# Bias of a gated unit's mixed products: eight one-row products replaced by two full ones

### Which function is being tuned?

```python
B_WIDTH, B_GROUPS, CHUNK = 512, 4, 128      # SEQ = 256: two chunks
B_GROUP_CH = B_WIDTH // B_GROUPS            # 128 channels per group

def spatial_gating(u, v, ln_g, ln_b, w_s, b_s):
    u = jax.nn.gelu(u)
    v = layer_norm(jax.nn.gelu(v), ln_g, ln_b)
    vc = v.reshape(b, s // CHUNK, CHUNK, B_GROUPS, B_GROUP_CH)
    w = jnp.where(tril[None], w_s, 0.0)
    mixed = jnp.einsum('gts,bnsgc->bntgc', w, vc) + jnp.swapaxes(b_s, 0, 1)[None, None, :, :, None]
    return u * mixed.reshape(b, s, B_WIDTH)
```

### What does the change do?

In each bank, one product comes first: the full 128 x 128 ones with the bias tile, whose 256 columns of two groups are read twice (once for each chunk) by a broadcast, over all 512 columns. It opens the accumulation. The bias tile holds the values in its row 0 and zeros in the 127 rows below. The four mixed products then add to it, and the eight one-row products are gone.

```diff
                     for i in range(2):
+                        mm(pe, acc[:, i, :].rearrange("p (g n t) -> p g n t", g=2, n=2), R("ones"),
+                           R("gmlp_bs", 2 * i * P, 2 * i * P + 2 * P).rearrange("p (g t) -> p g t", g=2).unsqueeze(2)
+                           .broadcast_to([P, 2, 2, P]), True, False)
                         for g in (2 * i, 2 * i + 1):
                             for n in range(2):
-                                o = acc[:, i, (g % 2) * S + n * P:(g % 2) * S + n * P + P]
-                                mm(pe, o, big[:, 16 * S + n * 512 + g * P:16 * S + n * 512 + g * P + P],
-                                   wsT[:, g * P:g * P + P], True, False)
-                                ins = mm(pe, o, R("ones", rows=slice(0, 1)), R("gmlp_bs", g * P, g * P + P, slice(0, 1)), False, True)
+                                ins = mm(pe, acc[:, i, (g % 2) * S + n * P:(g % 2) * S + n * P + P],
+                                         big[:, 16 * S + n * 512 + g * P:16 * S + n * 512 + g * P + P],
+                                         wsT[:, g * P:g * P + P], False, True)
                         ins.then_inc(gmlp_full, 1)
```

### What did one profiled run look like?

How to read it: one execution, slowest core, us unless ns; L and a number is a source line. 1 busy time by engine, 2 the same in 40 slices (tenths; PEclk the granted TensorE clock), 3 DMA queues, 4 the chain that set the end, 5 groups by cost and what they waited for, 6 DMA issues and landing times.

```text
span 2467.7 us, 30592 instructions
## 1 busy us (share of the span) xinstructions
PE 2343.7 (95%) x12016; PEld 1540.6 (62%) x12016; DVE 1017.9 (41%) x2423; ACT 554.8 (22%) x1338; POOL 65.4 (3%) x107
## 2 busy tenths in 40 slices
PE   8999999989999999999999999899899989989997
PEld 5689547768945777964786974668433348743333
DVE  1547761565675233766243767322200017220001
ACT  2423002342301222210223310222211122311111
POOL 1000000000000000000000001000000000000000
PEclk9999999999999999999999999999999999999999
DMA  9436753313765332665423567342899984289996
GB/s 367 174 136 235 277 196 146 150 56 119 267 258 209 120 119 103 240 257 221 167 106 122 192 267 298 137 173 86 352 374 397 390 357 194 98 324 422 404 382 270
DMA packets 67342, 564.91 MB, mean 229 GB/s; under 512 B 7161, under 2 KB 9522, under 8 KB 19586
## 3 DMA queue, kind: packets, MB, share of 16 engines
q1 hardware_dynamic: 47232, 470.60, 49.5%
q0 software_dynamic: 15696, 83.24, 8.8%
q10 hardware_dynamic: 4274, 9.12, 1.0%
HBM read 688.72 MB, written 26.45 MB: 290 GB/s over the span
## 4 chain that ended last, share of the span: by engine, by line
PE 84%; DMA 9%; DVE 4%; ACT 2%; issue 1%; SPq 0%; POOL 0%; POOLq 0%; DVEq 0%; ACTq 0%
PE work L489 65%; PE acc L489 17%; DMA weight_ring<-in_stream 5%; DMA ada_ring<-in_stream 1%; PE work L543 1%; PE acc L543 1%; DMA bias<-in_stream 1%; DMA bias<-bias_copies 1%; DMA expert_rows<-oT 0%; DMA bias_copies<-bias_rows 0%; DMA bias_rows<-att 0%; DVE oT L2095 0%; ACT big L1594 0%; DVE att L2403 0%; DVE big L2334 0%
## 5 line engine op out<-in xcount | busy, mean ns | idle before, releaser
L489 PE MATMUL work<-hT,weight_ring 128*128 128x256 f32 (+1 forms) x1856 | 372.0, 359 | 4.1 <-ACT hT L1641 2.2
L489 PEld LDWEIGHTS work<-hT,weight_ring 128*128 128x128 f32 x1856 | 323.9, 191 | 46.0 <-issue 8.3
L489 PE MATMUL work<-weight_ring,big 128*64 128x512 f32 (+2 forms) x1344 | 294.2, 587 | 13.5 <-DMA weight_ring<-in_stream 7.2
L489 PE MATMUL work<-oT,weight_ring 128*128 128x256 f32 (+1 forms) x1280 | 248.9, 352 | 0.0
L489 PEld LDWEIGHTS work<-oT,weight_ring 128*128 128x128 f32 x1280 | 216.5, 193 | 25.4 <-issue 2.2
L2818 DVE TENSOR_TENSOR big<-work,big 128x512 f32<-128x512 f32 x16 | 11.1, 692 | 476.4 <-PE work L489 476.4
L489 PEld LDWEIGHTS work<-weight_ring,big 128*64 128x64 f32 (+2 forms) x1344 | 89.4, 128 | 181.2 <-issue 178.8
L489 PE MATMUL work<-weight_ring,att 128*32 128x512 f32 (+2 forms) x640 | 172.6, 594 | 4.1 <-ACT att L1594 4.1
L1594 ACT ACTIVATE big<-work 128x512 f32<-128x512 f32 x133 | 76.5, 597 | 426.2 <-PE work L489 387.7
L489 PE MATMUL work<-weight_ring,hT 128*128 128x512 f32 x288 | 129.9, 603 | 15.6 <-DMA weight_ring<-in_stream 9.9
L2668 DVE SCALAR_TENSOR_TENSOR att<-ada_ring,silu_c,att 128x256 f32<-128x256 f32 x336 | 136.7, 479 | 0.0
(11 more groups left out here) (351 smaller groups left out, 3003.8 us busy)
## 6 DMA issues: line engine op xcount, KB each, us to landing
weight_ring<-in_stream SPq DMA_DIRECT2D x120, 2048.0 KB
weight_ring<-in_stream SPq DMA_DIRECT2D x226, 1024.0 KB, 7.6
ada_ring<-in_stream SPq DMA_DIRECT2D x56, 1024.0 KB
bias<-in_stream SPq DMA_DIRECT2D x56, 1024.0 KB
ada_ring<-in_ada_stream POOLq DMA_DIRECT2D x48, 1024.0 KB, 7.3
expert_rows<-oT POOLq DMA_DIRECT2D x20, 512.0 KB, 8.7
hT<-token_rows ACTq DMA_DIRECT2D x18, 512.0 KB
token_rows<-bias POOLq DMA_DIRECT2D x11, 512.0 KB, 17.2
```

The source lines that it names most:

```text
L489: return pe.matmul(o, a, b, start=start, stop=stop, skip_group_check=True)
```

### How long did it take before?

| what | value |
|---|---|
| time, median of 3 runs (lowest, highest) | 2473.09 us (2470.79, 2478.34) |
| profiled execution: own time, span | 2469.45 us, 2467.7 us |
| TensorE busy, share of the span | 2343.7 us, 95% |
| VectorE, ScalarE busy | 41%, 23% (rounded) |
| mean granted TensorE clock over the span | 0.984 |
| granted clock from 1690.7 to 1694.1 us | 1.00 |
| chain that ended last, by engine | PE 84%, DMA 9%, DVE 4%, ACT 2% |
| chain from 1689.95 to 1699.76 us | PE acc L489, 9.81 us, 40 instructions |

### What did the forecast say?

TensorE was taken to bound the kernel; with the clock holding, 3.8 us in the block plus 1.8 us behind gave 5.6 us, likeliest 5 us, mean of cases 4 us, so 2468 us from 2,470, range 2461 to 2474.

### Faster or slower?

The edit hardly moved the run time (-0.28%).

The kernel after takes 2466.76 us (median of 14 runs, 2461.67 to 2472.14) against 2473.99 us for the kernel before in the same comparison (14 runs). The ratio is 0.9972, 95% interval 0.9963 to 0.9982: some 7 us faster, 0.28%.

The account below looks back on a forecast made before the run.

Parts of the forecast that it names:

- What bounds the stretch: From first mixed product to output projection, TensorE runs without a gap and bounds the kernel; the gain should reach the end.
- The removed products: In the bias block, eight one-row products go, about four at 0.41 us and four at 0.72 us: 4.5 us saved.
- The added products: In the block, two products over 512 columns, two passes each at 0.47 us: 1.9 us at full clock, nearer 2.8 us if slow.
- The clock: With all passes full, the granted clock no longer falls to half in mid-block: 60% chance, 3.8 us gained in the block.
- The projection behind: If the clock holds, 46 passes of the output projection take 10.7 us instead of 12.5 us: 1.8 us gained.
- slower case: Clock still falls, its low stretch moving to denser products or returning later: some 10 us lost, 2481 us; slower given 0.04.

### Why was the prediction right, and where its sum was off?

The time went the way it was forecast, and 2466.76 us lies near the predicted 2468 and well inside its range. That it lies so near is in part luck, as the sum at the end of this section shows. The main cause, shown: before the change, eight one-row products stood between eight products of 128 rows. Filling all 128 rows, with the eight products left as many, as narrow and in the same places, gave the whole gain: 2463.73 us against 2473.75, ratio 0.9967 (0.9954 to 0.9980), beside 0.9972 (0.9963 to 0.9982) for the change itself. The replacement of eight products by two wide ones, which the change is by its words, is worth 0.08 us.

Step by step, with the distances between starts on TensorE in the traces:

- **What bounds the stretch** (TensorE, without a gap, and the gain carried to the end): right. The stretch from the first product of the block to the one behind the router went from 42.19 to 36.06 us, the rest of the kernel took 734.83 and 733.99 us, and the whole time fell by some 7 us.
- **The removed products** (eight at 0.41 or 0.72 us each) were priced where they stood, and the mixed products were left at 0.41 us each. This is the step that failed. The price did not belong to the product but to the change of row count beside it, and the mixed products paid it too. At full clock a pass of a mixed product came every 0.21 us before and every 0.11 us after; eight mixed products take 1.8 us and not the 3.3 us of the sum. With the bias over 64 rows, half of the array, each product still took 0.42 us at a clock of 1.00 and the block 6.67 us; with 128 rows it took 3.68. So the changing row count cost 3.0 us, 0.19 us for each of 16 products. With the one-row products grouped ahead of the mixed ones, the same sixteen products took 4.83 us instead of 9.01.
- **How that cost arises:** with 128 rows throughout, a weight load starts 0.11 us ahead of its product, under the product before. With 64 and 128 rows in turn, the first load of a product and the product itself are recorded with the same start. The Trainium skill, "TensorE: Matmul & The Clock Gate", section "Step-by-step: what each phase is for", says that weight loads are pulled ahead of running products where the row groups do not conflict or where the load goes to the background weight buffer. The traces agree in that such loads do run ahead among full products; why a load beside another row count does not was not tried.
- **The added products** (0.47 us a pass, 1.9 us for two at full clock): right, 0.96 + 0.86 = 1.8 us.
- **The clock** (at 60% it holds, since half of the passes no longer fill only one row): right, and the reason is shown. It stood at 1.00 through the block and the projection, where it had been 0.50 from about 1694 to 1704.5 us. With 64 rows it held in spite of the same spaces between the passes. With wide one-row products that followed closely (0.45 us for 512 columns) it fell after 3.6 us of them, with TensorE busy throughout. The Trainium skill, "TensorE: Matmul & The Clock Gate", section "What's actually happening", says that the gate follows how busy TensorE has been. Taken as busy time, that rule would have kept the clock in this last run; the measurement decides, and here it mattered how many rows were filled. One row pulled the clock down and 64 did not; what lies between was not tried.
- **The projection behind** was to give 1.8 us and gave 2.4: its 88 passes went from 21.40 to 19.00 us. The full-clock price was too high: it was scaled up from a group of 16 passes, 3.72 us or 0.23 us a pass, to 10.7 us for 46. In the long run of the projection a pass costs 19.00 / 88 = 0.216 us, so 46 cost 9.9 us.
- **Given back, and not foreseen:** the router's products, behind a wait of 2.16 us, ran at a mean clock of 0.72 instead of 1.00 and took 5.96 us instead of 4.27. It is no single trace: in the three kernels whose clock held in the block (the change, eight products over all rows, eight over 64) the router took 5.96 us, and in the five where it fell in the block 4.27. The prediction had put a low stretch that comes back later into its slower case, at some 10 us; it came back, at 1.7 us.

The sum was 3.8 us in the block and 1.8 behind, 5.6 in all, trimmed to 5. Measured: 5.4 in the block, 2.4 behind, less 1.7 at the router, 6.1 us in the traces, and 6.9 us by the ratio with an interval of 4.5 to 9.2. Two terms were put too low and one was left out, and they partly cancelled; that was luck. Of the 6.1 us, the clock is 2.96, net of the router (before against 64 rows), the changing row count 3.09 (64 rows against 128, projection included), and the number of products 0.08. The first two hold in this order only, as alternating products took 0.72 us each at the low clock and 0.41 at the full one: with one row kept and the products grouped, so that the clock still fell but the row count changed less often, 42.19 us became 36.69.

What stays open is why the clock falls at the router only where it has held before; all eight traces show the pattern, and none was built to explain it. A rival is that the moment decides at which the kernel comes to the wait ahead of the router, and not the earlier fall. Farther behind, the clock does fall at the same place in one trace and not in another, although it held in the block in both. Here are the windows from 267 to 277 us behind the router, first of the kernel after, then of the one with 64 rows:

```profile
1998.00:2008.00 10.00, 6.07 (x30) 2.45 (x30) 0.69 (x1) 1.58 (x3) 2.10 (x3) 1.00 0.82 320
1994.00:2004.00 10.00, 7.13 (x26) 2.63 (x26) 0.69 (x1) 1.58 (x3) 1.94 (x2) 0.83 0.82 325
```

The granted clock is 1.00 in the first and 0.83 in the second. So the 1.7 us at the router are measured, but not shown to be the price of a clock that held.

### What carries over to other kernels?

Price an instruction by its neighbours: where products with few rows stand between full ones, the full ones pay as well, here 0.19 us for each of 16. If the data lets it (zeros in the unused rows), fill all rows; if not, group the products by row count, which recovered nearly as much here (ratio 0.9974, 0.9964 to 0.9984) without another number of products. Look at the granted clock of every stretch where few rows are filled, and count what it costs the dense products behind; then look whether it falls at a later place instead.

### What did the runs show of the hardware?

- Products of 128 and of 64 rows in turn cost 0.42 us each in float32 with 128 columns, those of 128 rows alone 0.22, at full clock. One row in place of 64 makes no difference to this at full clock.
- Passes that fill one row pulled the granted clock to 0.50 (1.2 GHz) while TensorE was busy without a break (3.60 of 3.60 us); passes over all 128 rows with zeros in 127 of them did not (1.00 through the block). Rows of zeros counted as filled.
- A broadcast operand that reads 256 columns twice cost a full product nothing: 0.86 to 0.96 us for 512 columns in two passes, start to start, where the other full products of that size kept TensorE busy for 0.94 us each.
